# Experts' rows dealt and added back in plain fp32 instead of fp32r pairs

## The diff under test

Dealing: one plain fp32 copy of h takes the place of the fp32r pair, so each product of `pick` is one fp32 matmul and not two fp32r ones. Adding back: the down rows go to the tokens as one plain fp32 matmul; ScalarE copies one half and VectorE the other, into two alternating buffers. The rows for it are the picking columns times the gate, turned by TensorE once a group; the spreading products, the comparison on VectorE and the products that pick the gate go. The low half of `opa` becomes a nineteenth place for weights. The first unit of the next layer is split after the last pair's rows are copied (on VectorE inside the closing norm), and the first tile behind a norm runs its three parts one after the other, the parts with the low operands last.

```diff
+        opa_whole = [unrounded(f"opa_whole_{i}", [P, KD * S], 4 * KD * S * (1 - i)) for i in range(2)]
...
-        N_PLACE = NRAW + NSPLIT + NOWN + 7
+        N_PLACE = NRAW + NSPLIT + NOWN + 8
...
+        def rows_low_last(pe, o, u, x, t, by):
+
+            for part, (x_part, w_part) in enumerate(((0, 0), (1, 0), (0, 1))):
+                for k in range(KD):
+                    if part == 0 and k % 4 == 0:
+                        pe.wait_ge(*sig.at("hT_hi", f"{by} T{t}{k // 4}"))
+                    if x_part and k % 4 == 0:
+                        pe.wait_ge(*sig.at("dve_took", f"{by} T{t}{k // 4}"))
+                    if w_part and k % 4 == 0:
+                        lo_ready(pe, u, k // 4)
+                    last = pe.matmul(o, x[x_part][:, k, t * P:(t + 1) * P], u.pair[w_part][:, k, :],
+                                     start=part == k == 0, stop=part == 2 and k == KD - 1)
+            return last
...
         def norm_vector_close(dve, feed, label):
...
             new(0)
             mean(1)
+            split_vector_half(dve, u, 0)
+            turned_lo_half(dve, label, 0, 0)
+            turned_lo_half(dve, label, 0, 1)
+            split_vector_half(dve, u, 1)
             gain(1)
-            turned_lo_half(dve, label, 0, 0)
             variance(1)
-            turned_lo_half(dve, label, 0, 1)
             new(1)
             turned_lo(dve, label, 1)
...
-            def spread(p):
-
-                b = banks.take(pe, n_(f"rows {p}"), "dve_took", among=4)
-                for j in range(2):
-                    e_ = 2 * p + j
-                    last = pe.matmul(PS[:, b, j * S:(j + 1) * S], one_hot[:, e_:e_ + 1].to_broadcast([16, P]), gT[:, :],
-                                     start=True, stop=True)
-                last.then_inc(*sig.mark("ps", n_(f"spread {p}")))
...
                     for j in range(2):
                         for t in range(NT):
-                            for part in range(2):
-                                last = pe.matmul(PS[:, b, j * S:(j + 1) * S], h_split[part][:, t, 2 * kk + j, :],
-                                                 to_slot[:, t, :, :].rearrange("p e s -> p (e s)"), start=t == part == 0,
-                                                 stop=t == part == 1)
+                            last = pe.matmul(PS[:, b, j * S:(j + 1) * S], h_again[:, t, 2 * kk + j, :],
+                                             to_slot[:, t, :, :].rearrange("p e s -> p (e s)"), start=t == 0, stop=t == 1)
                     last.then_inc(*sig.mark("ps", n_(f"pick {group} {kk}")))
...
+                b = banks.take(pe, n_(f"slots {group}"), "dve_took", among=4)
+                for j in range(2):
                     for t in range(NT):
-                        last = pe.matmul(PS[r0:r0 + SLOTS, b, j // 2:j // 2 + 1], to_slot[:, t, j, :].bitcast(F32),
-                                         gate[:, t, e_:e_ + 1], start=t == 0, stop=t == 1)
-                last.then_inc(*sig.mark("ps", n_(f"pick gate {group}")))
+                        last = transpose(pe, PS[:, b, j * S + t * P:j * S + (t + 1) * P],
+                                         to_slot_gated[:, t, 2 * j:2 * j + 2, :].rearrange("p e s -> p (e s)"))
+                last.then_inc(*sig.mark("ps", n_(f"slots {group}")))
...
+                last_pair = p == N_PAIR - 1
+                for half, t in ((0, 0), (1, 0), (0, 1), (1, 1)) if last_pair else ((0, 0), (0, 1), (1, 0), (1, 1)):
                     if t == 0:
+                        pe.wait_ge(*sig.at(("moe_act", "dve_took")[half], n_(f"down {p} {half}")))
+                    last = pe.matmul(PS[:, 4 + 2 * t + half, :], from_slot[:, p // 2 % 2, p % 2, t * P:(t + 1) * P],
+                                     y_e[:, p % 2, half, :], start=p == 0, stop=last_pair)
+                    if last_pair and (half, t) == (1, 0):
                         last.then_inc(*sig.mark("ps", n_("ln2") + " t0"))
                 last.then_inc(*sig.mark("ps", n_(f"add {p}")))
```

More of the change, by code:

```diff
@@ L322, in build @@
         opa = (sb("opa_hi", [P, KD, S], F32R), sb("opa_lo", [P, KD, S], F32R))
+        opa_whole = [unrounded(f"opa_whole_{i}", [P, KD * S], 4 * KD * S * (1 - i)) for i in range(2)]
         opb = (sb("opb_hi", [P, 4, S], F32R), sb("opb_lo", [P, 4, S], F32R))
-        one_hot, steps_and_slots = sb("one_hot", [16, 16], F32R), sb("steps_and_slots", [P, S], F32R)
-        gT = steps_and_slots[0:16, :]
+        opb_whole = [unrounded(f"opb_whole_{i}", [P, 4 * S], 4 * 4 * S * (1 - i)) for i in range(2)]
+        steps_and_slots = sb("steps_and_slots", [P, 32], F32R)
         steps_s = (steps_and_slots[:, 0:16], steps_and_slots[:, 16:32])
-        y_e = (sb("expert_rows_hi", [P, 2, 512], F32R), sb("expert_rows_lo", [P, 2, 512], F32R))
-        rows_whole = unrounded("unit_at_rows", [P, UNIT])
+        expert_rows = sb("expert_rows", [P, UNIT])
+        y_e = expert_rows.rearrange("p (i h n) -> p i h n", i=2, h=2)
         unit_own = sb("units_of_experts", [P, NOWN, UNIT])
@@ L371, in of_expert @@
             return name.startswith(("gate ", "up ", "down "))
-        N_PLACE = NRAW + NSPLIT + NOWN + 7
-        AT_OWN = range(NRAW + NSPLIT, N_PLACE - 7)
-        AT_A, AT_LOW, AT_HIGH, AT_PARAMS, AT_PLE, AT_GAINED, AT_ROWS = range(N_PLACE - 7, N_PLACE)
+        N_PLACE = NRAW + NSPLIT + NOWN + 8
+        AT_OWN = range(NRAW + NSPLIT, N_PLACE - 8)
+        AT_A, AT_LOW, AT_HIGH, AT_PARAMS, AT_PLE, AT_GAINED, AT_ROWS, AT_OPA = range(N_PLACE - 8, N_PLACE)
         IN_ARENA = (AT_A, AT_LOW, AT_HIGH, AT_PLE, AT_GAINED)
@@ L385, in place_of @@
             return {AT_A: mem(11264, UNIT), AT_LOW: mem(0, UNIT), AT_HIGH: mem(2048, UNIT), AT_PARAMS: pslot,
-                    AT_PLE: mem(4096, UNIT), AT_GAINED: mem(6144, UNIT), AT_ROWS: rows_whole}[i]
+                    AT_PLE: mem(4096, UNIT), AT_GAINED: mem(6144, UNIT), AT_ROWS: expert_rows, AT_OPA: opa_whole[1]}[i]
         def assign_places():
@@ L409, in assign_places @@
                     left, v = 6 * N_EXP, used[f"ple gate 3 {name[-1]}"] + 1
-                    for i, at in ((AT_A, -1), (AT_LOW, -1), (AT_HIGH, -1), (AT_PARAMS, -0.5), (AT_GAINED, -0.4),
+                    for i, at in ((AT_A, -1), (AT_LOW, -1), (AT_HIGH, -1), (AT_OPA, -0.9), (AT_PARAMS, -0.5), (AT_GAINED, -0.4),
                                   (AT_PLE, v + 0.5), (AT_ROWS, -2)):
@@ L417, in assign_places @@
                            (left > 10 or i != NRAW + d) and
-                           (left > 12 or i in AT_OWN or (i in IN_ARENA) == (left <= len(IN_ARENA)))]
+                           (left > 12 or i in AT_OWN or i == AT_OPA or (i in IN_ARENA) == (left <= len(IN_ARENA)))]
                 at = min(allowed, key=lambda i: free_from[i])
@@ L477, in load_unit @@
                     sp.wait_ge(*{AT_A: sig.at("ps", f"mla y {l}"), AT_LOW: sig.at("ps", f"mla y {l}"),
-                                 AT_HIGH: sig.at("ps", f"mla y {l}"), AT_PARAMS: sig.at("norm_dve", f"ln1 {l} new1"),
+                                 AT_HIGH: sig.at("ps", f"mla y {l}"), AT_OPA: sig.at("ps", f"ln1 {l} t1"),
+                                 AT_PARAMS: sig.at("norm_dve", f"ln1 {l} new1"),
                                  AT_PLE: sig.at("moe_dve", f"h and ple {l}"),
@@ L488, in split_scalar, with split_vector_half @@
                 act.activation(u.flat[0][:, c:e], u.x[:, c:e], ACT.Copy).then_inc(*sig.mark("w_hi", u.u, i))
+        def split_vector_half(dve, u, i):
+            c, e = u.halves[i]
+            dve.wait_ge(*sig.at("w_hi", u.u, i))
+            dve.tensor_tensor(u.flat[1][:, c:e], u.x[:, c:e], u.flat[0][:, c:e].bitcast(F32),
+                              ALU.subtract).then_inc(*sig.mark("w_lo", u.u, i))
         def split_vector(dve, u):
[L491 to L494, removed]
+            for i in range(2):
+                split_vector_half(dve, u, i)
         def use(pe, name):
@@ L593, in project_rows @@
                         halfway()
-                    for k in range(u.k):
+                    if norm and t == 0:
+                        last = rows_low_last(pe, PS[:, b[t], 0:n], u, x, t, norm)
+                    for k in range(u.k if t or not norm else 0):
                         kk = k0 + k
@@ L652, in project_tiles @@
                         turn_tile(pe, norm, 1)
-                    for k in range(KD):
+                    if t == 0 and norm and norm.startswith("ln2 "):
+                        last = rows_low_last(pe, PS[:, b, 0:S], u, x, t, norm)
+                    for k in range(KD if t or not norm or not norm.startswith("ln2 ") else 0):
                         if norm and k % 4 == 0:
@@ L783, in norm_vector, with norm_vector_close @@
                 turned_lo(dve, label, 1)
-        def norm_vector_close(dve, label):
+        def norm_vector_close(dve, feed, label):
+            u = dense_units[feed.made]
+            feed.made += 1
             def mean(t):
@@ L1314, in scalar_block1 @@
```

(100 more changed lines are left out.)

## The program it belongs to

```python
def grouped_moe(h, router_w, router_b, w_gate, w_up, w_down):
    ...
    gate = jnp.sum(jax.nn.one_hot(idx, N_EXPERTS, dtype=jnp.float32) * wts[..., None], axis=-2)
    ...
    for e in range(N_EXPERTS):                       # 16 experts, 2 of them per token
        hid = jax.nn.silu(h @ w_gate[e]) * (h @ w_up[e])
        out = out + gate[..., e:e + 1] * (hid @ w_down[e])
    return out

def first_block(...):
    for i in range(DEPTH):                           # DEPTH = 2
        ...
        ffn = grouped_moe(h, ...)
        ple = jax.nn.sigmoid(h @ ple_gate[i]) * (p[i] @ ple_proj[i])
        h = layer_norm(DEEPNORM_ALPHA * h + ffn + ple, ln2_g[i], ln2_b[i])
```

## The kernel as it stood

| | before |
|---|---|
| median time | 1674.86 us |
| span of the profiled execution | 1675.9 us |
| TensorE matmuls, busy | 1635.3 us (98%) |
| VectorE, busy | 890.5 us (53%) |
| ScalarE, busy | 721.8 us (43%) |
| HBM read over the span | 245 GB/s |
| chain that ended last, TensorE's share | 90% |

### Profiler output for the unedited kernel

One profiled execution on the slowest core, in us unless ns is written; L12 is line 12 of the kernel. 1 busy time (PEld: TensorE's weight loads), 2 busy tenths in 40 slices (PEclk: granted clock), 3 DMA queues, 4 the chain that ended last, 5 costly groups with the idle time before them and its releaser, 6 DMA issues.

```text
span 1675.9 us, 25227 instructions
## 1 busy us (share of the span) xinstructions
PE 1635.3 (98%) x10724; PEld 1285.9 (77%) x10724; DVE 890.5 (53%) x1190; ACT 721.8 (43%) x1084; POOL 32.6 (2%) x56
## 2 busy tenths in 40 slices
PE   8999999998999999997999999999999999999998
PEld 7878644435988644434989998989989899988997
DVE  7777421104677411104658656655566676575555
ACT  4775211112675211113655544544456564444443
POOL 0000000000000000000000000000000000000000
PEclk9999999998999999998999999999999999999999
DMA  9637999997837999997745565555556455555552
GB/s 270 230 126 283 353 416 418 416 417 255 269 134 271 357 416 418 417 417 273 218 136 175 176 202 176 193 184 185 192 157 199 134 169 177 201 192 185 185 192 76
DMA packets 193109, 413.07 MB, mean 246 GB/s; under 512 B 16416, under 2 KB 130848, under 8 KB 176608
## 3 DMA queue, kind: packets, MB, share of 16 engines
q1 hardware_dynamic: 191904, 409.81, 68.3%
q10 hardware_dynamic: 1088, 1.57, 0.4%
HBM read 409.52 MB, written 1.84 MB: 245 GB/s over the span
## 4 chain that ended last, share of the span: by engine, by line
PE 90%; DVE 3%; DMA 3%; ACT 2%; issue 1%; SPq 1%; POOL 0%; ACTq 0%; DVEq 0%
PE PS L1700 13%; PE PS L513 11%; PE PS L517 11%; PE PS L514 11%; PE PS L521 9%; PE PS L525 9%; PE PS L524 9%; PE PS L1723 5%; DMA weights_raw<-in_w_in 3%; PE PS L540 2%; PE PS L1676 2%; PE PS L1732 2%; DVE hT_lo L729 1%; DVE weights_low L493 1%; ACT arena L863 0%
## 5 line engine op out<-in xcount | busy, mean ns | idle before, releaser
L493 DVE TENSOR_TENSOR weights_low<-weights_raw,weights_hi 128x1024 fp32r<-128x1024 f32 x368 | 431.2, 1216 | 199.7 <-ACT weights_hi L488 198.8
L488 ACT ACTIVATE weights_hi<-weights_raw 128x1024 fp32r<-128x1024 f32 x368 | 365.7, 1046 | 136.6 <-PE PS L525 66.6
L513 PE MATMUL PS<-hT_hi,weights_hi 128*128 128x256 f32 (+1 forms) x1456 | 411.4, 283 | 0.9 <-ACT bias L955 0.9
L517 PE MATMUL PS<-hT_hi,weights_low 128*128 128x256 f32 (+1 forms) x1456 | 409.6, 281 | 1.4 <-DVE weights_low L493 1.4
L514 PE MATMUL PS<-hT_lo,weights_hi 128*128 128x256 f32 (+1 forms) x1456 | 409.2, 281 | 0.0
L513 PEld LDWEIGHTS PS<-hT_hi,weights_hi 128*128 128x128 f32 (+1 forms) x1456 | 274.6, 189 | 4.8 <-issue 2.7
L517 PEld LDWEIGHTS PS<-hT_hi,weights_low 128*128 128x128 f32 (+1 forms) x1456 | 274.8, 189 | 2.0 <-DVE weights_low L493 1.8
L514 PEld LDWEIGHTS PS<-hT_lo,weights_hi 128*128 128x128 f32 (+1 forms) x1456 | 274.8, 189 | 1.2
L525 PE MATMUL PS<-weights_hi,opa_lo 128*128 128x512 f32 x384 | 152.6, 397 | 0.0
L521 PE MATMUL PS<-weights_hi,opa_hi 128*128 128x512 f32 x384 | 152.4, 397 | 0.2
L524 PE MATMUL PS<-weights_low,opa_hi 128*128 128x512 f32 x384 | 151.0, 393 | 0.0
(11 more groups left out here) (335 smaller groups left out, 2367.7 us busy)
## 6 DMA issues: line engine op xcount, KB each, us to landing
weights_raw<-in_w_in SPq DMA_DIRECT2D x80, 1024.0 KB, 5.5
weights_raw<-in_w_ff SPq DMA_DIRECT2D x64, 1024.0 KB, 5.2
arena<-in_w_down SPq DMA_DIRECT2D x22, 1024.0 KB, 22.8
arena<-in_w_gate SPq DMA_DIRECT2D x20, 1024.0 KB, 15.0
weights_raw<-in_w_up SPq DMA_DIRECT2D x20, 1024.0 KB, 17.3
weights_raw<-in_w_gate SPq DMA_DIRECT2D x20, 1024.0 KB, 17.6
arena<-in_w_up SPq DMA_DIRECT2D x16, 1024.0 KB, 13.7
weights_raw<-in_w_down SPq DMA_DIRECT2D x16, 1024.0 KB, 16.0
```

The lines of the kernel that those rows point to most:

```text
L488: act.activation(u.flat[0][:, c:e], u.x[:, c:e], ACT.Copy).then_inc(*sig.mark("w_hi", u.u, i))
L493: dve.tensor_tensor(u.flat[1][:, c:e], u.x[:, c:e], u.flat[0][:, c:e].bitcast(F32), ALU.subtract).then_inc(*sig.mark("w_lo", u.u, i))
L513: pe.matmul(o, w[0], x[0], start=start, stop=False)
L517: return pe.matmul(o, w[1], x[0], start=False, stop=stop)
```

## Forecast, written ahead of the run

TensorE was taken to bound the experts' stage; per layer +11.9 dealing, +9.6 adds, -3.5 spread, -1 small products, -2.0 stage's end and +1 closing norm gave +16 us, +32 in all: 1706 us, between 1694 and 1716.

## On the chip

Run time went up by 2.4%.

The changed kernel took 1715.95 us (median of four runs, 1715.18 to 1716.51) against 1674.88 us before: 41 us more, a ratio of 1.0245 with a 95% interval of 1.0232 to 1.0257.

A forecast was written before the change was run, and what follows sets the result against it.

The forecast's parts named there:

- TensorE bounds the stage, so its added work counts one for one: Experts' stage: TensorE busy 20.00 of 20 us, so work added there lengthens the stage one for one.
- The rival, that DMA is the true limit and hides the added work: Experts' stage: only the nineteenth unit and shorter tail show, about 1666 us; chance 0.08 for any faster result.
- One plain fp32 product costs nearly four fp32r ones and replaces two: Dealing: 128 picks at 0.12 us become 64 at 0.43, adding 11.9 us a layer.
- 9.6 us in adds: Adding back: a pair goes from 2.04 to 3.4 us, +9.6 us a layer for seven pairs.
- the spread: Adding back: the spreading products go, about -3.5 us a layer.
- small products: Experts' stage: the gate's products and the slots' transposes about cancel, -1 us a layer.
- the stage's end: Last down products to closing norm: one copy per engine and two fp32 adds, estimated 2.8 us, -2.0 a layer.
- VectorE's split inside the norm costs about 1 us more than the reordered first tile gives back: Closing norm: the split delays the second tile's rows more than the reordered parts give back, about +1 us a layer.
- The nineteenth place is worth nothing here: Weights in the experts' stage: the place only lets DMA run ahead, which a slower TensorE doesn't need.

## Looking back

### Why the prediction was right, and where it was off

The forecast was slower, 1706 us between 1694 and 1716; the measured 1715.95 us lies at the upper edge of that, 0.05 us inside and so by luck, as the four runs spread from 1715.18 to 1716.51 us. The direction and the main cause were right: TensorE bounds the experts' stage, and a plain fp32 product costs it more than the two fp32r products that it replaces. The sum was 9 us short, most of it because the closing norm's part was far too small.

- **TensorE bounds the stage, so its added work counts one for one.** Held. The experts' stage grew by 17.1 and 16.8 us in the two layers, with TensorE busy 20 of 20 us in a window inside it before and after. The rival, that DMA is the true limit and hides the added work, fell: the kernel before with only its adding back changed to plain fp32 was already 7.5 us slower.
- **One plain fp32 product costs nearly four fp32r ones and replaces two.** This is the main cause of the measured outcome, and the ratio came out near three and a half. The dealing of one group of four experts took 4.02 us in fp32r pairs and 7.01 us in plain fp32. With the dealing put back to pairs and no nineteenth place for weights the kernel took 1688.8 us, against 1716.5 us with that place alone left out, and each layer's experts took 12.3 us less, against 11.9 in the forecast.
- **The adding back costs 9.6 us in adds, less 3.5 for the spread, 1 for small products and 2 at the stage's end.** Near: +3.1 forecast, +4.7 and +4.5 measured with it alone. An add of a pair went from 2.04 to 3.53 us, where 3.4 were forecast, and the stage's end from about 4.9 to 2.8 us, as estimated. What was left out are two new waits of TensorE: 1.3 us until VectorE has copied the first group's turned rows, and 1.2 us for the last expert's hidden rows, since the half add-back that stood there is gone. With these the sum would be some 6 us a layer; where the rest came back was not traced.
- **VectorE's split inside the norm costs about 1 us more than the reordered first tile gives back.** This is the step that failed, by its size, and nothing measured stood behind its figure. The closing norm and what follows cost 4.7 us in layer 0 and 2.5 us in layer 1. With the closing norm, the split of the next layer's first unit and the order of the first tile's parts put back together, the kernel took 1708.1 us, 7.9 us less than the changed one. The forecast counted only how late the second tile's rows come (the second tile followed the first after 7.87 us and not 4.92). It missed two things. In layer 0 the next layer's parameters and weights queue behind the second tile's norm and were issued 10.0 us after the first tile's mark, and not 6.8, so TensorE waited 1.8 us more for them. And in both layers TensorE's granted clock fell to 0.50 a second time, for about 3.4 us in which TensorE was busy throughout, about 1.7 us lost each time. With the closing norm put back neither occurred.
- **The nineteenth place is worth nothing here.** Held: with this place for weights left out and the rest as changed, the kernel took 1716.45 us.

Stage by stage the difference of 39.4 us between the two profiled spans is 24.6 us for the dealing, 9.2 for the adding back, 7.2 for the closing norm and what hangs on it, and -1.7 before the first experts. About half of the last lies around a stretch at half the clock, 7 us long before the change and 3.5 us after it; the other half was not explained. It also stood in the kernels with the dealing or the closing norm put back, and not in the one with both.

### What to carry to other kernels

Count a matmul by its columns and passes, not by its instructions: one plain fp32 product in place of two fp32r products halved the calls here and took 1.7 times as long, on an engine that had no slack. Taking work from engines with slack (VectorE 24 us less here) did not make up for it. Before work is moved into a norm or another handover, look also at what the DMA queue has waiting behind its end, because a delay there can come back as late weights, as it did in one of two layers here.

### What the runs showed of the hardware

A plain fp32 product of 256 columns is two records that advance at 0.219 us each; an fp32r product is one record at 0.12 us. At the granted clock of 1.00 (2.4 GHz) the fp32 record thus takes about two cycles for a column and the fp32r record about one, which the count of records hides.

The granted clock fell to half, 1.2 GHz, where TensorE had run short of work at layer 0's closing norm: before the change it was 0.50 from 399.8 to 409.8 us, with TensorE busy in 6.0 of the 10 us, and after it from 421.6 to 425.0 us, behind a wait of 3.1 us. A second stretch at 0.50, from 442.1 to 445.5 us, followed two waits of 0.8 and 1.0 us for late weights, and did not come behind a like wait of 0.9 us in the profiled execution with the dealing put back. In layer 1 a second one, from 831.2 to 834.5 us, followed waits of 1.6 and 0.8 us that were not for weights. In these stretches fp32r records of 256 columns came every 0.21 us, and right behind them every 0.12 us.
